# PSUM banks of the dilated attention: both unit outputs in one bank, three banks for the projections of the next pass

## The edit

For units of the dilated attention the output goes to bank 6 in both cases, at columns 0 to 63 for even units and 64 to 127 for odd ones. Bank 7 joins banks 2 and 3 in the rotation of the fills from the second pass on, the gates' fills behind the last pass among them. Before the output of a dilated unit starts, TensorE waits until the output of the unit just before it is emptied, where it was that of two units before. Nothing that is computed changes.

```diff
-            u["o"] = ps[:, 6 + s % 2, 0:HD]
+            u["o"] = ps[:, 6, s % 2 * HD:(s % 2 + 1) * HD] if who == "act" else ps[:, 6 + s % 2, 0:HD]
             if bias is None:
                 u["product"] = ps[:, 6 + s // 2 % 2, 0:2 * P]
                 u["o"] = ps[:, 6 + s // 2 % 2, (s % 2 + 4) * HD:(s % 2 + 5) * HD]
...
                         else:
-                            fill_bank.append(i % 4 if n != 2 or p is steps[0] else 2 + i % 2)
+                            fill_bank.append(i % 4 if n != 2 or p is steps[0] else (2, 3, 7)[i % 3])
...
                 def values(s, u0):
                     nonlocal pg
                     u = units[s]
-                    if s - 2 >= u0:
-                        v = units[s - 2]
+                    apart = 1 if u["who"] == "act" else 2
+                    if s - apart >= u0:
+                        v = units[s - apart]
                         pe.wait_ge(o_freed_dve if v["who"] == "dve" else o_freed_act, v["o_count"])
```

## The computation

```python
DIL_PATTERNS = ((128, 1), (512, 4), (2048, 16))
for l in range(DEPTH):
    xn = rms_norm(x, norm_g[l])
    proj = xn @ w_in[l]
...
    for gi, (w, r) in enumerate(DIL_PATTERNS):
        o, lse = dilated_group(cq5[:, :, gi], ck5[:, :, gi], cv5[:, :, gi], r, w // (2 * r), dil_bias[gi])
        outs.append(o)
        lses.append(lse)
    alpha = jax.nn.softmax(jnp.stack(lses, axis=0), axis=0)
    y_c = jnp.sum(alpha[..., None] * jnp.stack(outs, axis=0).astype(jnp.float32), axis=0)
...
    x = x + jnp.sum(gates * branch, axis=2) @ w_out[l]
```

```python
logits = jnp.einsum("bnqkgd,bnskd->bnkgqs", qb, kband).astype(jnp.float32) * scale + bias
m = jnp.max(logits, axis=-1, keepdims=True)
e = jnp.exp(logits - m)
ssum = jnp.sum(e, axis=-1, keepdims=True)
p = (e / ssum).astype(v.dtype)
out = jnp.einsum("bnkgqs,bnskd->bnqkgd", p, vband)
```

## Where the time went without the edit

| what | value |
|---|---|
| time, median of 3 runs | 2976.74 us (2974.19 to 2979.92) |
| the profiled execution: its own time, its span | 2975.42 us, 2973.6 us |
| TensorE matmul busy | 2750.3 us (92% of the span) |
| VectorE / ScalarE / GpSimd busy | 1353.9 / 1070.9 / 626.2 us |
| chain that ended last | PE 79%, DVE 8%, ACT 5%, issue 4% |
| line 892 (fills and merge products) in that chain | 19% of the span |
| mean granted TensorE clock | 0.970 |

### One profiled run, no edit

The page is one execution under the profiler, slowest core; times in us unless marked ns, Lnnn a source line. Parts: engine busy times, 40 slices in busy tenths (PEclk is TensorE's granted clock), DMA queues, the critical chain, the costliest instruction groups (busy, mean ns, idle before and its releaser), DMA issues.

```text
span 2973.6 us, 36963 instructions
## 1 busy us (share of the span) xinstructions
PE 2750.3 (92%) x13836; PEld 2261.9 (76%) x13836; DVE 1353.9 (46%) x2871; ACT 1070.9 (36%) x2141; POOL 626.2 (21%) x337
## 2 busy tenths in 40 slices
PE   7899999899998889999979999999999889899997
PEld 6677787788777778877776778787887777788775
DVE  3574458523434355523145734584233443555222
ACT  4463117403444525511135621273134445254112
POOL 2101420132111122232220024201321112222321
PEclk9999999999999999999989999999999999999998
DMA  7000210021111131112050011100211112211122
GB/s 240 22 1 19 54 41 10 10 63 39 38 42 37 43 96 36 36 38 99 23 179 15 1 27 51 44 1 19 61 41 42 37 31 73 72 36 36 43 92 78
DMA packets 204198, 146.03 MB, mean 49 GB/s; under 512 B 21688, under 2 KB 187192, under 8 KB 203976
## 3 DMA queue, kind: packets, MB, share of 16 engines
q1 hardware_dynamic: 190188, 137.08, 16.1%
q10 hardware_dynamic: 13824, 6.49, 0.8%
HBM read 124.44 MB, written 27.49 MB: 51 GB/s over the span
## 4 chain that ended last, share of the span: by engine, by line
PE 79%; DVE 8%; ACT 5%; issue 4%; DMA 1%; POOL 1%; SPq 1%; ACTq 0%; POOLq 0%; DVEq 0%; another core or an unknown queue 0%
PE ps L892 19%; PE ps L855 9%; PE ps L857 9%; PE ps L856 9%; PE ps L997 5%; PE ps L1070 4%; PE ps L1038 4%; PE ps L954 4%; PE ps L955 4%; PE ps L956 4%; PE ps L1022 3%; PE ps L1007 2%; PE ps L999 2%; SPq L733 1%; DVE nm L1655 1%
## 5 line engine op out<-in xcount | busy, mean ns | idle before, releaser
L2059 POOL CAST wh<-wraw 128x1024 fp32r<-128x1024 f32 (+2 forms) x162 | 177.4, 1095 | 2242.3 <-PE ps L857 889.7
L855 PE MATMUL ps<-xh,wh 128*128 128x512 f32 x1120 | 441.7, 394 | 3.0 <-ACT pt_split L1547 2.2
L857 PE MATMUL ps<-xh,wl 128*128 128x512 f32 x1120 | 437.8, 391 | 0.0
L856 PE MATMUL ps<-xl,wh 128*128 128x512 f32 x1120 | 437.8, 391 | 0.0
L2061 POOL TENSOR_TENSOR wl<-wraw,wh 128x1024 fp32r<-128x1024 f32 (+2 forms) x162 | 421.6, 2602 | 13.0
L892 PE MATMUL ps<-xh,wh 128*128 128x512 f32 x864 | 362.6, 420 | 33.9 <-DVE bk_stack L1733 16.7
L892 PE MATMUL ps<-xh,wl 128*128 128x512 f32 x864 | 353.0, 409 | 0.0
L892 PE MATMUL ps<-xl,wh 128*128 128x512 f32 x864 | 352.1, 408 | 0.0
L855 PEld LDWEIGHTS ps<-xh,wh 128*128 128x128 f32 x1120 | 211.8, 189 | 47.0 <-ACT pt_split L1547 3.0
L857 PEld LDWEIGHTS ps<-xh,wl 128*128 128x128 f32 x1120 | 211.4, 189 | 45.0
L856 PEld LDWEIGHTS ps<-xl,wh 128*128 128x128 f32 x1120 | 211.9, 189 | 43.0
(11 more groups left out here) (213 smaller groups left out, 4758.5 us busy)
## 6 DMA issues: line engine op xcount, KB each, us to landing
wraw<-in_w_in_dram SPq DMA_DIRECT2D x128, 512.0 KB, 3.9
xres<-acc SPq DMA_DIRECT2D x2, 4096.0 KB, 15.8
toep<-toep_row SPq DMA_DIRECT2D x32, 256.0 KB, 10.8
wraw<-in_w_branch_dram SPq DMA_DIRECT2D x64, 128.0 KB, 3.8
wraw<-in_w_out_dram SPq DMA_DIRECT2D x16, 512.0 KB, 3.7
acc<-xres SPq DMA_DIRECT2D x16, 512.0 KB, 7.5
dil_out<-cst ACTq DMA_DIRECT2D x96, 66.0 KB, 1.6
att<-dil_out SPq DMA_DIRECT2D x48, 132.0 KB, 2.5
```

Of the source, the lines that this page charges most:

```text
L855: pe.matmul(dst, ah, bh, start=i == 0, stop=False)
L856: pe.matmul(dst, ah, bl, start=False, stop=False)
L857: last = pe.matmul(dst, al, bh, start=False, stop=i == len(ks) - 1)
L2059: inc(pool.tensor_copy(high, raw), w_hi)
```

## Timing with the edit

Run time went up by 0.57%.

The change makes the kernel slower. It took 2995.93 us (median of 5 runs, 2990.37 to 3000.04) against 2979.39 us for the kernel before (2974.19 to 2984.56): a ratio of 1.0057, 95% interval 1.0039 to 1.0076, or about 17 us. The predicted range ended at 2986 us. The profiled execution of the changed kernel is the slowest of its five (3000.04 us) and has a span of 2998.2 us, that of the kernel before 2973.6 us; the two traces thus differ by 24.6 us, more than the medians do.

What follows compares the result with a forecast made beforehand. The prediction took TensorE to set the end in the dilated passes, idle there behind VectorE's long rest of k. Its terms, -3 + 4.5 + 1, made about +2 us, so 2979 us, range 2972 to 2986.

Steps and rivals of the forecast that it cites:

- the three terms: Dilated branch: -3 us after first k fills, +4.5 us after second ones, +1 us at the branch end; about +2 us.
- The third bank removes the wait of the fills for a bank: Third fill after the first k fill: TensorE's wait for its bank goes, 8 waits, 23.6 us over both layers.
- The wait only moves to the next unit output: Line 1022: the next output needs VectorE's copy of the transposed probabilities, made after the long rest, so the wait moves there.
- After the first fill of k, 0.4 us gained, at eight places 3 us: Unit output there starts at about 964.85 instead of 965.24, 0.4 us gained; eight such places give about 3 us.
- After the second fill of k, 0.4 to 0.5 us lost at ten places: Output there must also await ScalarE's copy, ending 975.99 against a start at 975.57; ten places lose 4 to 5 us.
- 1 us for the drain: Branch end, no fills between outputs: each output waits for ScalarE to empty the one before; 1 us for both layers.
- The rival that was written down: First k fills: VectorE's copy comes early enough, most of 23.6 us saved, about 2955 us; faster by over 0.2%: chance 0.10.

## Looking back

### Why the prediction was wrong

The forecast was 2979 us, no measurable change; the measured 2995.93 us is 17 us above the kernel before. **The main cause is the rule that came with sharing a bank: each unit output now waits until ScalarE has copied out the output of the unit just before, where it was two units before.** Put alone into the kernel before, with all banks as they were, this rule gave 3000.93 us, a ratio of 1.0078 (1.0065 to 1.0091), which is the whole loss and more. The forecast knew this rule and its waits, but priced them at 5.5 us in sum and set a gain of 3 us against them (the three terms make 2.5 us, which it rounded to 2).

- **"The third bank removes the wait of the fills for a bank."** Right. The waits at the fills for a bank, 32.0 us in all and 23.6 of them put down to the rest of k, are gone from the trace.
- **"The wait only moves to the next unit output."** Right, and it is why the third bank brings so little. With the shared output bank and only two fill banks TensorE waited 35.8 us for output copies and 32.0 us at the fills, and with three fill banks 67.4 us for output copies; the times were 2997.0 and 2995.9 us. Behind both stands VectorE's 4.2 us for the rest of a k projection: with two operations there for four, the changed kernel took 2943.87 us and its waits for output copies fell to 31.6 us.
- **"After the first fill of k, 0.4 us gained, at eight places 3 us."** The start was right, the gain was not. At the place that the forecast read, VectorE's rest began 6.79 us later than before (966.30 for 959.51 us) and the output at 971.63, which is 964.84 on the old trace's time scale; 964.85 had been forecast, and 965.24 was the old start. But the logits of the next unit came 4.96 us after the output, where it had been 4.26. Before, two fill matmuls, a pair of logits and the output already ran at the half clock while TensorE came back from its wait, and the last three fill matmuls of the step ran faster again; now all ten fill matmuls behind the output ran at the half clock. Work done ahead of the wait took nothing off the slow stretch, which began when TensorE started again and took about 5 us in both traces. So the 0.4 us gained became 0.3 us lost there, and over all eight places, by the starts of the logits around them, 4.5 us were lost where 3 had been counted as gain; in the other kernels with the shared bank and four operations for the rest it was 4.2 to 5.5.
- **"After the second fill of k, 0.4 to 0.5 us lost at ten places."** The wait is there: VectorE's copy ended at 981.61, ScalarE's at 982.19, and the output began at 982.24. The price was wrong. TensorE came later to these places, so its idle time there didn't grow: at the eight of them in passes two to five it was 18.6 us before and 17.2 with the change. Yet these stretches became longer by 6.5 us: three of the eight lost 8.0 us together, and the others changed little or gained. The two in the first pass lost 0.5 us each, as forecast. At one of the three, 2.40 us of idle time were followed by 6 us at a granted clock of 0.50, where before 2.45 us of idle time were followed by 6 us at 1.00. The sum had no term for matmuls at the lower clock. This part isn't the same in every execution: the kernel that has the change in these five passes and the last pass as before lost 4.8 us at the first fills and nothing at the second ones (0.9 us shorter).
- **The five passes together** became longer by 12.0 us where minus 3 and plus 4.5 had been forecast. 3.4 us of it are idle time of TensorE (56.5 to 59.9, the waits of 0.15 us and more added up), the other 8.6 are the same matmuls at the lower clock. In the kernel with the last pass as before it was 4.8 us in all, while the kernel before, profiled twice, differed by 1.2.
- **The last pass was not looked at.** The forecast counted only places at fills of k. In the sixth pass, beside the fills of the gates, a step is 2.14 us and ScalarE puts two table loads of 1.28 us around each sigmoid. With a wait two units back this lag stayed hidden; one unit back it gave waits of 0.58, 0.95 and 0.95 us in each layer and made the pass 35.14 us instead of 31.88: 2.5 us of idle time more, and 0.75 us more of matmuls, as those behind each wait took longer. That is 6.5 us over both layers, the largest term that is the same in every profile: the change, the rule alone, the change with two fill banks and the change with the rest of k in two operations all have 35.13 to 35.15 us there. It is shown twice: with the last pass as before, 31.88 us again and 2988.2 us in all, and with the gates copied instead of put through a sigmoid, so that no table is loaded, 31.88 us too and 2986.9 us in all.
- **"1 us for the drain."** It was 3.1 us over both layers in the profiled pair (13.1 to 16.3), 2.1 of them idle time; the kernel before, profiled again, had 12.4. The longest wait in each drain grew from 1.82 to 2.65 us, behind the last of those table loads: with the gates copied the drains took only 10.8 us.
- **The rival that was written down,** a time of 2955 us if VectorE's copy came early enough, didn't come about, since VectorE's copy stands behind the long rest. Once that rest took two operations for four, the changed kernel took 2943.87 us.

The failed step, then, is the sum's idea of where the new wait bites. It priced the wait only where TensorE stood idle already and at the end of the branch, priced it as idle time alone, and counted a gain at the first fills of k that turned into a loss. Of the 24.6 us by which the two traces differ, 6.5 are the last passes, 3.1 the drains, 3.4 idle time and 8.6 slow matmuls in the five passes, and 2.9 lie outside the branch. That trace is of the slowest of five executions; the medians differ by 17 us, so the slow matmuls of a usual execution are likely fewer.

Without the rule, while the bank is shared, ScalarE could read bank 6 while TensorE writes it. The Trainium skill, in "PSUM — Partial Sum Buffer", section "PSUM bank collisions raise a hardware error", asks that PSUM be guarded by semaphores by bank, or by bank and 32-partition quadrant, and not by address. No run here shows such a collision, and a shared bank with the wait two units back was not tried. What decides whether the clock falls after a wait of some 2.4 us stays open, and so does whether the third bank saves a few us: the kernels with two fill banks were 1 and 5 us slower than the change, with intervals that overlap.

### What to carry to other kernels

Two output buffers put in one PSUM bank, and guarded by bank, act as one buffer: here a lag of the emptying engine that a whole step used to hide came to the open. So go through each kind of step, also those without idle time, and compare the moment at which the emptying engine is done with the moment at which TensorE comes back; here a step of 2.14 us beside two table loads of 1.28 us had no room, and each layer's last pass became 3.3 us longer. And before a bank is spent on taking a wait away, look at what releases the next instruction behind it: if the same engine releases both, the wait moves, and shortening that engine's work is what pays. Here two operations for four took 52 us off the changed kernel; half of the rest's rows hold other numbers in that kernel, so it shows what the time is worth and is not one to use as it stands.

### What the runs showed of the hardware

- A VectorE subtraction over 128 partitions x 512 elements from PSUM took 1.05 to 1.09 us behind a fill of k, the same as one over 64 partitions (four in 4.17 us). Over the whole run it was 0.68 to 1.09 us, and 0.68 to 1.09 over 64 partitions too. Two for four halved the stretch.
- At the lower clock level matmuls of 512 columns stand 0.43 us apart in the trace (920.87, 921.30, 921.73 with the change), at the upper one 0.23 (916.18, 916.41, 916.65 before). The Trainium skill, in "TensorE: Matmul & The Clock Gate", section "Wait — 56ns, not 53.3ns?", gives 426.7 ns from start to start at 1.2 GHz, and the trace agrees; at 2.4 GHz it gives 215.7 ns, and the 0.23 us of these matmuls are a little longer.
- The length of a wait alone didn't tell the clock behind it. The same idle time, to 0.05 us, was followed by 6 us at the full clock in one trace and by 6 us at half of it in the other.
